# A full block first at each seam, and an opening that loads x by quarters between the weight chunks

**Profiler page.** One profiled execution on the slowest core, in us unless ns is written; L12 is line 12 of the kernel. 1 busy time (PEld: TensorE's weight loads), 2 busy tenths in 40 slices (PEclk: granted clock), 3 DMA queues, 4 the chain that ended last, 5 costly groups with the idle time before them and its releaser, 6 DMA issues.

```text
span 2665.3 us, 34528 instructions
## 1 busy us (share of the span) xinstructions
PE 2585.1 (97%) x13199; PEld 2199.4 (83%) x13199; DVE 1988.8 (75%) x3385; ACT 1209.4 (45%) x1747; POOL 15.1 (1%) x32
## 2 busy tenths in 40 slices
PE   5999999999999999999999889999999999999999
PEld 4888888888888887888888789888887898888787
DVE  6888988998889986565555667667886567668875
ACT  3444444444444444335555345443445354433453
POOL 0000000000000000000000000000000000000000
PEclk9999999999999999979999969999999799999999
DMA  7777778777778776535444534444345354434444
GB/s 265 282 256 274 256 258 292 267 266 288 246 262 312 262 245 230 180 124 183 136 135 174 162 91 160 143 129 140 127 158 187 99 174 147 138 127 152 134 157 142
DMA packets 265045, 517.03 MB, mean 194 GB/s; under 512 B 16496, under 2 KB 20784, under 8 KB 263984
## 3 DMA queue, kind: packets, MB, share of 16 engines
q1 hardware_dynamic: 263280, 508.43, 55.7%
q0 software_dynamic: 1600, 6.38, 0.9%
HBM read 512.68 MB, written 2.10 MB: 193 GB/s over the span
## 4 chain that ended last, share of the span: by engine, by line
PE 82%; DVE 13%; issue 3%; ACT 1%; DMA 0%; DVEq 0%; SPq 0%; ACTq 0%
PE proj L505 14%; PE proj L507 14%; PE proj L506 14%; PE proj L1038 7%; PE proj L1040 7%; PE proj L1039 6%; PE scores L564 3%; DVE w_lo L1566 2%; DVE arena L1684 2%; PE proj L1030 2%; PE proj L1033 2%; PE proj L1032 2%; PE turn L571 1%; PE attended L579 1%; PE attended L581 1%
## 5 line engine op out<-in xcount | busy, mean ns | idle before, releaser
L1566 DVE TENSOR_TENSOR w_lo<-w_raw,w_hi 128x1024 fp32r<-128x1024 f32 (+1 forms) x768 | 929.3, 1218 | 323.9 <-ACT w_hi L1067 264.2
L1067 ACT ACTIVATE w_hi<-w_raw 128x1024 fp32r<-128x1024 f32 (+1 forms) x768 | 803.1, 1053 | 727.4 <-PE proj L507 406.7
L505 PE MATMUL proj<-w_hi,xt_lo 128*128 128x512 f32 x1696 | 677.1, 399 | 3.3 <-DVE w_lo L1566 3.2
L507 PE MATMUL proj<-w_hi,xt_hi 128*128 128x512 f32 x1696 | 664.1, 392 | 0.0
L506 PE MATMUL proj<-w_lo,xt_hi 128*128 128x512 f32 x1696 | 663.0, 391 | 0.0
L1038 PE MATMUL proj<-w_hi,xt_lo 128*128 128x512 f32 x992 | 402.5, 406 | 4.5 <-DVE w_lo L1566 4.4
L1040 PE MATMUL proj<-w_hi,xt_hi 128*128 128x512 f32 x992 | 387.3, 390 | 0.0
L1039 PE MATMUL proj<-w_lo,xt_hi 128*128 128x512 f32 x992 | 386.8, 390 | 0.0
L505 PEld LDWEIGHTS proj<-w_hi,xt_lo 128*128 128x128 f32 x1696 | 320.6, 189 | 68.6 <-issue 4.2
L507 PEld LDWEIGHTS proj<-w_hi,xt_hi 128*128 128x128 f32 x1696 | 319.9, 189 | 68.6
L506 PEld LDWEIGHTS proj<-w_lo,xt_hi 128*128 128x128 f32 x1696 | 320.6, 189 | 63.5
(11 more groups left out here) (352 smaller groups left out, 2799.2 us busy)
## 6 DMA issues: line engine op xcount, KB each, us to landing
w_raw<-in_dsa_w_in_dram SPq DMA_DIRECT2D x160, 1024.0 KB, 7.3
w_raw<-in_w_in_dram SPq DMA_DIRECT2D x120, 1024.0 KB, 5.0
arena<-in_w_ada_dram SPq DMA_DIRECT2D x192, 512.0 KB, 6.0
w_raw<-in_w_out_dram SPq DMA_DIRECT2D x32, 1024.0 KB, 5.0
w_raw<-in_mla_w_in_dram SPq DMA_DIRECT2D x24, 1024.0 KB, 5.1
w_raw<-in_dsa_w_out_dram SPq DMA_DIRECT2D x16, 1024.0 KB, 5.0
w_raw<-in_mla_w_out_dram SPq DMA_DIRECT2D x16, 1024.0 KB, 5.1
w_raw<-in_mla_w_ukv_dram SPq DMA_DIRECT2D x8, 1024.0 KB, 5.3
```

The source lines that it names most:

```text
L505: mm(o, xt[1][:, k0 + kk, tok], WH[:, c % 2, k, 0:n], start=first, stop=False)
L507: ins = mm(o, xt[0][:, k0 + kk, tok], WH[:, c % 2, k, 0:n], start=False, stop=last)
L1067: A(WH[:, c % 2, 2 * q:2 * q + 2, 0:n], RAW[:, c % 4, 2 * q:2 * q + 2, 0:n], ACT.Copy).then_inc(hi_made, 1)
L1566: V.tensor_tensor(WL[:, c % 2, ks, 0:n], RAW[:, c % 4, ks, 0:n], WH[:, c % 2, ks, 0:n].bitcast(F32), ALU.subtract).then_inc(lo_made, 1)
```

**Timings so far.**

| what | before |
|---|---|
| time, median of 3 runs | 2665.25 us (2664.84 to 2667.1) |
| the profiled execution, its span | 2667.07 us, 2665.3 us |
| TensorE matmul busy, VectorE busy, ScalarE busy | 97%, 75%, 45% of the span |
| mean granted TensorE clock | 0.978 |
| TensorE share of the chain that ended last; VectorE's | 82%; 13% |
| TensorE's longest waits: first transposes for the constants' load | 12.9 us |
| the same, narrow matmuls for `xt_lo` (9 waits) | 12.7 us |
| `w_lo` subtraction on VectorE, mean | 1218 ns |
| seams, by TensorE's rows: last full block ends, narrow block ends | 1133 to 1160 us; about 1523 to 1570 us; about 2099 to 2132 us |

**Task.**

```python
x -> layer_norm(alpha*x + dilated_mixer(x))      # w_in 2048 x 20480, rope, windowed attention, 3 dilations
x -> layer_norm(alpha*x + mla_mixer(x))          # w_in 2048 x 3136 (q rank 512, kv rank 512, 64 k_pe, 2048 z)
x -> x + gate_l * (mix_l(h_l) @ w_out_l)         # l = 0, 1: w_in 2048 x 7704, incl. 16 + 16 narrow columns
     h_l = rms_norm(x, norm_w_l) * (1 + scale_l) + shift_l
     shift_l, scale_l, gate_l = split(silu(c) @ w_ada_l + b_ada_l)
```

**Patch.** The opening issues x in four quarters between the first weight chunks, the first chunk in two halves, and only the identity and the angle constants ahead; TensorE turns one quarter between half chunks, the rope tables are made later, the masks load later. At each seam the block order changes: a full block of 512 columns comes first, its first two chunks by token tile, with the eight parts in an order that takes tokens 0 and 1 alternately; the narrow block comes second and is computed turned, with the weights as the stationary operand (48 matmuls of 256 columns in place of 96 of 64 or 32). VectorE makes the first block's six `w_lo` halves between the parts. In the last two layers the first full block is one that was computed feature-major before; it is now token-major and turned by 8 transposes. The gate work moves from slot 9 to slots 14 to 17. ScalarE's order follows VectorE's.

```diff
-MLA_IN_COLS = [(1024, 64), (0, 512), (512, 512)]
+MLA_IN_COLS = [(0, 512), (1024, 64), (512, 512)]
...
+AT_RANKS, AT_KP = (18, 27), (20, 22)
...
+X_AT = (0, 4, 6, 8)
...
-IN_COLS = [(C_LR, 32), (C_DQ, 512), (C_DQ + 512, 512), (C_DQ + 1024, 512), (C_GQK, 512), (C_GV, 512), (C_DZ, 512),
+IN_COLS = [(C_DQ, 512), (C_LR, 32), (C_DQ + 512, 512), (C_DQ + 1024, 512), (C_GQK, 512), (C_GV, 512), (C_DZ, 512),
...
-NARROW, FULL = 6, 8
+FIRST, NARROW, AHEAD = 6, 14, 12
+PARTS = [(0, 0), (0, 1), (1, 0), (1, 1), (0, 2), (1, 2), (0, 3), (1, 3)]
...
+AT_DQ, AT_GATES, AT_DECAY, AT_CONV, AT_NATURAL = 14, 17, 17, 16, (21, 29, 37)
...
+            sp.dma_start(CST[:, 0:K_MASK], io["constants"][:, 0:K_MASK]).then_inc(ident_loaded, 16)
+            load_x(0)
+            first = w[0:CK * P, 0:BW].rearrange("(k p) n -> p k n", p=P)
+            sp.dma_start(RAW[:, 0, 0:2], first[:, 0:2]).then_inc(first_half_loaded, 16)
+            sp.dma_start(RAW[:, 0, 2:4], first[:, 2:4]).then_inc(raw_loaded[0], 16)
+            sp.dma_start(small[:, 0:2].bitcast(I32), io["positions"]).then_inc(pos_loaded, 16)
+            sp.dma_start(small[:, 2:4].bitcast(I32), io["positions_2"]).then_inc(pos_loaded, 16)
+            load_x(1)
+            load(1, w, CK, 0)
+            sp.dma_start(small[:, 48:64], io["c_2"]).then_inc(S("c_loaded"), 16)
+            load(2, w, 2 * CK, 0)
+            load_x(2)
+            load(3, w, 3 * CK, 0)
+            load_x(3)
+            sp.dma_start(CST[:, K_MASK:K_END], io["constants"][:, K_MASK:K_END]).then_inc(cst_loaded, 16)
+            sp.dma_start(PROWS[0:96, :], io["b_ada_2"].rearrange("l (k n) -> (l k) n", n=P)).then_inc(rows_loaded, 16)
+            sp.dma_start(PROWS[96:128, :], io["norm_w_2"].rearrange("l (k n) -> (l k) n", n=P)).then_inc(rows_loaded, 16)
             for i in range(DSA_ITERS):
-                for b in range(9):
+                for b in range(i == 0, 9):
...
-            def narrow_part(c, b, t, g, n, base):
-
-                if t == 0 and g == 0:
+            def tokens_part(c, b, t, a, base):
+
+                if t == 0 and a == 0:
                     pe.wait_ge(dve_evacuated, b + 1)
                     pe.wait_ge(act_evacuated, b + 1)
-                    pe.wait_ge(lo_made, 8 + 2 * c + 2)
-                pe.wait_ge(turn_lo, 2 + base + 4 * t + g + 1)
+                pe.wait_ge(turn_lo, 2 + base + 2 * t + a + 1)
+                o, tok, w = PJ[b % 2][t][:, :], slice(t * P, (t + 1) * P), (c + a) % 2
+                for q in range(2):
+                    if t == 0:
+                        pe.wait_ge(lo_made, 8 + 2 * (c + a) + q + 1)
+                    for k in (2 * q, 2 * q + 1):
+                        kk = CK * a + k
+                        mm(o, XTL[:, kk, tok], WH[:, w, k, :], start=kk == 0, stop=False)
+                        mm(o, XTH[:, kk, tok], WL[:, w, k, :], start=False, stop=False)
+                        ins = mm(o, XTH[:, kk, tok], WH[:, w, k, :], start=False, stop=False)
+                    if t == 1:
+                        ins.then_inc(half_used, 1)
+
+            def first_block(c, b, base, turn_part, late):
+
+                turn_part(0)
+                turn_part(1)
+                tokens_part(c, b, 0, 0, base)
+                if not late:
+                    turn_part(2)
+                tokens_part(c, b, 0, 1, base)
+                if late:
+                    turn_part(2)
+                turn_part(3)
+                tokens_part(c, b, 1, 0, base)
+                turn_part(4)
+                turn_part(5)
+                tokens_part(c, b, 1, 1, base)
+                turn_part(6)
+                pe.wait_ge(turn_lo, 2 + base + 6)
+                half_chunk(c + 2, b, 2, 0)
+                turn_part(7)
+                half_chunk(c + 2, b, 2, 1)
+                pe.wait_ge(turn_lo, 2 + base + 8)
+                half_chunk(c + 3, b, 3, 0)
+                half_chunk(c + 3, b, 3, 1)
+
+            def narrow_turned(c, b, n):
+
+                pe.wait_ge(dve_evacuated, b + 1)
+                pe.wait_ge(act_evacuated, b + 1)
+                pe.wait_ge(lo_made, 8 + 2 * c + 2)
                 hi, lo = [x[:, c % 2].rearrange("p k n -> p (k n)")[:, 0:KT * n].rearrange("p (k n) -> p k n", k=KT)
                           for x in (WH, WL)]
-                o, tok = PJ[b % 2][t][:, 0:n], slice(t * P, (t + 1) * P)
-                for kk in range(4 * g, 4 * g + 4):
-                    mm(o, XTL[:, kk, tok], hi[:, kk, :], start=kk == 0, stop=False)
-                    mm(o, XTH[:, kk, tok], lo[:, kk, :], start=False, stop=False)
-                    ins = mm(o, XTH[:, kk, tok], hi[:, kk, :], start=False, stop=kk == KT - 1)
-                if t == 1 and g == 3:
-                    ins.then_inc(half_used, 2)
-
-            def turn(src, groups, k):
-
-                for g in range(groups * T):
-                    t = g % T
-                    pe.wait_ge(turn_lo, k + g + 1)
+                o = PJ[b % 2][0][0:n, 0:256]
+                for kk in range(KT):
+                    mm(o, hi[:, kk, :], XTL[:, kk, :], start=kk == 0, stop=False)
+                    mm(o, lo[:, kk, :], XTH[:, kk, :], start=False, stop=False)
+                    ins = mm(o, hi[:, kk, :], XTH[:, kk, :], start=False, stop=kk == KT - 1)
+                ins.then_inc(half_used, 2)
...
-            pe.wait_ge(cst_loaded, 16)
-            pe.wait_ge(x_loaded, 16)
-            turn(X, 4, 0)
-            wait_x(8)
-            pe.wait_ge(rows_loaded, 32)
-            nc.tensor.transpose(TP[0][:, 0:P], PROWS, IDENT).then_inc(rows_turned, 1)
+            pe.wait_ge(ident_loaded, 16)
+            turn_in(0)
...
+                if h in (0, 2, 4, 6):
+                    wait_x(h + 2)
                 half_chunk(h // 2, h // 8, h // 2 % 4, h % 2)
+                if h + 4 in X_AT:
+                    turn_in(X_AT.index(h + 4))
+                if h == 8:
+                    wait_x(8)
+                    pe.wait_ge(rows_loaded, 32)
+                    pe.wait_ge(cst_loaded, 16)
+                    nc.tensor.transpose(TP[0][:, 0:P], PROWS, IDENT).then_inc(rows_turned, 1)
...
+            first_block(C_MLA_IN, B_MLA_IN, 16, turn_x, False)
+            narrow_turned(chunk_at(C_MLA_IN, NARROW), B_MLA_IN + 1, MLA_IN_COLS[1][1])
...
+                yield AT_DQ
+                pe.wait_ge(S("dq_copied"), l + 1)
+                for a in range(4):
+                    for t in range(T):
+                        o = (a % 2) * 256 + t * P
+                        ins = nc.tensor.transpose(TP[a // 2][:, o:o + P], DQN[:, t, a * P:(a + 1) * P], IDENT)
+                ins.then_inc(S("dq_turned"), 1)
...
+                first_block(c0, b0, 36 + 16 * l, turn_h, l == 0)
+                narrow_turned(chunk_at(c0, NARROW), b0 + 1, IN_COLS[1][1])
+                early, side = Side(gates(l)), Side(mixers(l))
+                early.upto(15)
...
 
             side, turns = Side(windows()), Side(y_turns())
+            angles()
             for h in range(DSA_HALVES + 32):
                 slot = h - 3
                 side.upto(slot)
                 low_half(h // 2, h % 2)
+                if h in X_AT:
+                    lo_in(X_AT.index(h))
+                if h == 2:
+                    sines()
+                if h == 5:
+                    tables_of()
                 if slot >= 7 and slot % 8 in (7, 0) and slot <= DSA_HALVES:
                     dsa_evac((slot - 7) // 8, (slot + 1) % 8)
                 turns.upto(slot)
@@ -1856,25 +1989,32 @@
...
             last_block(0, C_DSA_OUT, B_DSA_OUT + 3, 0)
-            low_narrow(C_MLA_IN, MLA_IN_COLS[0][1])
+            low_in(C_MLA_IN, 6)
             norm_take(0)
             norm_part(0, 0)
+            low_in(C_MLA_IN, 7)
             norm_part(0, 1)
             lo_x(0)
             last_block(0, C_DSA_OUT, B_DSA_OUT + 3, 1)
+            low_in(C_MLA_IN, 8)
+            lo_x(1)
+            norm_take(1)
+            norm_part(1, 0)
+            low_in(C_MLA_IN, 9)
+            norm_part(1, 1)
+            lo_x(2)
             norm_part(0, 2)
-            lo_x(1)
+            lo_x(3)
+            norm_part(1, 2)
+            low_in(C_MLA_IN, 10)
+            lo_x(4)
             norm_part(0, 3)
-            norm_take(1)
-            lo_x(2)
-            norm_part(1, 0)
-            lo_x(3)
-            norm_part(1, 1)
-            low_half(chunk_at(C_MLA_IN, FULL), 0)
-            lo_x(4)
-            norm_part(1, 2)
             lo_x(5)
+            low_in(C_MLA_IN, 11)
             norm_part(1, 3)
             dve.sem_inc(par_free, 1)
...
+            def rest_h(l, c0):
+
+                affine(l, 2)
+                if l > 0:
+                    low_in(c0, 9)
+                lo_h(l, 2)
+                affine(l, 3)
+                lo_h(l, 3)
+                affine(l, 4)
+                low_in(c0, 10)
+                lo_h(l, 4)
+                affine(l, 5)
+                lo_h(l, 5)
+                low_in(c0, 11)
```

(184 more changed lines are left out.)

338 lines of the change are left out of this document (153 added, 185 removed).

**Outcome.** Faster: a run takes 1.4% less time than it did.

The kernel after takes 2626.82 us (median of 4, 2626.71 to 2628.15), the kernel before 2665.05 us in the same runs: ratio 0.9856, 95% interval 0.9839 to 0.9873, so 38 us less. The forecast was 59 us less.

The account below looks back on a forecast made before the run. TensorE, busy 97% of the span, was taken to set the end, with VectorE the limit inside seams. Opening 18 plus seams 45 less 4 given back makes 59 us saved: 2606 us, range 2588 to 2632.

Parts of the forecast that it names:

- The opening: Start of the kernel: x in quarters and half a chunk ahead let TensorE start sooner, saving about 18 us.
- the first matmul's time: In the opening: the first projection matmul, at 34.91 us before, was estimated to start at 10 to 11 us.
- The first seam: First seam: a full block replaces 27 us of narrow block, transposes and waits; expected gain 10 us.
- some half clock: At the seams: some microseconds of TensorE at half clock were already taken off the expected gains of 10, 18 and 17 us.
- The second and third seam: Last two seams: narrow blocks cost 47 and 33 us before; expected gains of 18 and 17 us from the full block.
- VectorE would limit the seam: Inside the seams: VectorE becomes the limit, so part of the gain stays as waits.
- The sum of VectorE's own work: Inside a seam: norm and affine parts, `xt_lo` and six `w_lo` halves at 1.22 us add to 27 to 40 us.
- Work given back later: After the seams: later side work in the slots may give back about 4 us.
- The way to end slower: First blocks: waits keep half clock, 19 us a seam; opening's gain eaten, mixers stalled: 2675 us; chance of slower 0.03.

**Why the prediction was right in the direction and too large in the size.**

**Main cause of the 38 us.** Two gains that add up. The opening is worth 13.4 us: that much the kernel before gained with the new opening alone, and its three seams stayed as long as they were. The seams are worth the other 25. There the kernel before covered VectorE's chain of norm parts with 96 narrow matmuls at half clock, some 0.2 us each. With these same matmuls widened to 512 columns the kernel before took 2660.69 us against 2665.55, its seams each 2 us shorter and the granted clock at 0.96 to 1.00. So a full block's matmuls cost nothing there, and with the clock back the seams gained no more than these 2 us each. The change puts a useful full block into that time and pays for the narrow block behind it, whose 48 turned matmuls took 5.4 us at the first seam (1151.98 to 1157.42 us). The block order, the turned form and the moved gates were changed together at the seams; what each is worth alone was not run.

**The opening: forecast 18 us, measured 13 to 14.5.** That TensorE starts sooner when x comes by quarters was right; the first matmul's time was not. It was expected at 10 to 11 us and started at 13.19 us (34.91 before), since VectorE waited until 9.31 us for the positions and computed angles before its first weight subtraction at 10.71 us. A further wait of 2.65 us stands at 24.88 us: the second quarter of x was turned by 19.49 us, but ScalarE made the sines first and rounded it at 22.27 us.

**The first seam: forecast 10 us, measured 12.9.** Right, and on the safe side: some half clock had been expected there, and the granted clock was 1.00 over the stretch.

**The second and third seam: forecast 18 and 17 us, measured 4.9 and 7.9.** This is the step that failed. The prediction said that VectorE would limit the seam and that part of the gain would stay as waits, and then gave the larger gains to these two seams, which had been the longer ones (47 and 33 us against 27). Two things were mis-sized in it. First, what can be won does not follow the length of a seam: it is the first block's matmuls that fit into VectorE's chain, less the narrow block behind it, and behind the last low half of x the stretches became shorter by 13.2, 13.4 and 11.0 us at the three seams. Second, the chain itself grew. From the last matmul of the layer before to the last low half of x, it went from 42.7 to 51.2 us at the second seam and from 29.5 to 32.6 at the third, but only from 25.8 to 26.1 at the first. Of the 13.1 us missing at the second seam, 4.6 are the first error and 8.5 the second; of the 9.1 at the third, 6.0 and 3.1.

The sum of VectorE's own work, forecast at 27 to 40 us, was not the short term: it was busy for 23.5, 35.8 and 23.8 us of the three chains, 4 to 5 us more than before at each. What the sum left out is that VectorE also waits in its chain, 15.5 us at the second seam (11.2 before) and 8.8 at the third, but 2.6 at the first. A difference between the seams that goes with it: at the first, a transposed part needs only its rounding and subtraction; at the last two an affine step on VectorE stands between transposes and rounding, and TensorE, VectorE and ScalarE take turns. That this is the reason was not tested by itself.

Three runs show parts of it, each on the kernel after. With TensorE's waits filled by idle matmuls the granted clock rose from 0.91 and 0.96 to 0.99 at the two seams, and they became 1.6 and 1.7 us shorter, so half clock is not the main part. With the six weight subtractions of the first block left out at both, they became 4.5 and 3.2 us shorter, the largest single part, in line with VectorE's work standing in the chain; it is 7.7 us of the 13.5 us by which VectorE's busy time fell. With one transpose issued ahead of a group of matmuls they became 2.1 and 0.9 us shorter. These parts were not run together, and without the subtractions the second seam's chain is still 46.7 us, 4.0 more than before, so how they add up stays open.

**Work given back later: forecast 4 us, measured 1 to 2.** In the profiles it lies in the layer behind the second seam, 386.9 us before and 389.1 after. In the three runs that changed only the last two seams this layer took 387.5 to 387.6 us, so most of that growth is not the change's.

**The way to end slower, half clock all through each first block, 2675 us,** didn't come. At the first seam the clock stayed at 1.00, and at the second it was 0.91 over the stretch, so its condition was met only in parts of the last two seams. Its price of 0.43 us a matmul was sound: in the opening before, two starts at half clock lie 0.43 us apart (38.03 and 38.46 us). In the Trainium skill, the page "TensorE: Matmul & The Clock Gate", section "Wait — 56ns, not 53.3ns?", gives 426.7 ns from start to start for 512 columns at half clock. The trace agrees.

**What to carry to other kernels.**

Where one engine's serial chain sets the length of a seam, the gain of overlapping is the useful work that fits inside, less what is put behind it and less what the chain grows by; here the longest seam gave the least. Price the chain with its engine's waits, not with its work alone. Before wide work is moved in, widen what is there: if the time stays, the room is free. Work added to the chain's engine counted in part (4.5 and 3.2 us of the 6.8 and 6.7 us left out at each seam), and so did a transpose queued behind matmuls (2.1 and 0.9 us), so try issuing the next part's first step before the long group.

**What the runs showed of the hardware that was not expected.**

Matmuls of 64 columns went with a granted clock of 0.50 in a stretch where TensorE was busy all the time, 10.00 of 10.00 us, and those of 32 columns at 0.51 where it was busy for 22.50 of 25.00 us. The same matmuls with 512 columns went at 1.00 at the first and third seam and at 0.96 at the second, although their waits for `xt_lo` still added to 11.0 us over the three seams, against 12.7 us before.

A float32 matmul of 512 columns took 0.86 us, with two records in the trace, at a granted clock of 1.00 (28 of them in 24.19 us); one of rounded operands took 0.23 us. In the Trainium skill, the page "FP8 and Floating Point Precision", section "TensorE Precision Notes", states that true FP32 takes 4 passes through the array. The trace agrees: 0.86 us is close to four times 0.23 us.
